# A mixture-of-experts layer: the first step's weight copies moved ahead of the last search, and the shared expert's products dealt out anew

## What was changed

The shared products are taken one after the other from a list, so many at a time, where they were named by tile and range. Ahead of the first search 17 of the 32 stand instead of 14. The job `sgu` 0 comes ahead of `table` in the list of jobs, which moves it, the table and the loop's PSUM banks by one. VectorE's first weight copy stands ahead of its fourth `find_rows`, ScalarE's ahead of the second `rows_turned`, and GpSimd's ahead of the fourth gather.

```diff
-    jobs += [("router", "act"), ("count", "dve"), ("rank", "dve"), ("loads", "dve"), ("pos", "dve"), ("bstart_col", "dve"), ("bstart_row", "dve"), ("table", "dve")]
-    jobs += [(("sgu", m), ("act", "dve")[m % 2]) for m in range(4)]
+    jobs += [("router", "act"), ("count", "dve"), ("rank", "dve"), ("loads", "dve"), ("pos", "dve"), ("bstart_col", "dve"), ("bstart_row", "dve"), (("sgu", 0), "act"), ("table", "dve")]
+    jobs += [(("sgu", m), ("act", "dve")[m % 2]) for m in range(1, 4)]
...
-            for n in range(AHEAD):
+            for n in range(AHEAD - 1):
                 gather(n, n, n)
             pool.wait_ge(tables_ready, 1)
...
             move_down(0)
+            gather(AHEAD - 1, AHEAD - 1, AHEAD - 1)
...
             shared_gate(1)
+            move_second(0)
             rows_turned(1, 1)
-            move_second(0)
             silu(0)
...
             pick_rows(3)
+            move_first(0)
             find_rows(3, 3)
             pick_rows(AHEAD)
-            move_first(0)
             shared_up(1)
...
+            shared_left = [(m, k) for m in range(TT) for k in range(KT)]
+
+            def shared_products(n):
+
+                for _ in range(n):
+                    m, k = shared_left.pop(0)
+                    at = (m // 2 + 2 * (m % 2)) * P
+                    if k == 0:
+                        start_job(("sgu", m))
+                    mm = pe.matmul(bank(("sgu", m)), sgu_w[:, k, at:at + P], u2T[:, k], start=(k == 0), stop=(k == KT - 1))
+                    if k == KT - 1:
+                        end_job(mm)
...
             pe.wait_ge(shared_in[0], 16)
-            shared_product(0, range(5))
+            shared_products(5)
...
             end_job(mm)
+            shared_products(1)
             pe.wait_ge(less_ready, 1)
             product("rank", lambda k: ones_b[:], lambda k: less_b, dst=bank("rank")[:, 0:P], tiles=1)
-            shared_product(0, range(5, 6))
+            shared_products(1)
...
-            shared_product(0, range(6, KT - 1))
+            shared_products(3)
             pe.wait_ge(over_ready, 2)
             product("table", lambda k: id_cols[:, k:k + 1], lambda k: over[:, k], dst=bank("table")[0:1, 0:TABLE], tiles=2)
-            shared_product(0, range(KT - 1, KT))
-            shared_product(1, range(6))
+            shared_products(7)
...
             find(0)
-            shared_product(1, range(6, KT))
-            shared_product(2, range(3))
+            shared_products(4)
             find(1)
-            shared_product(2, range(3, 7))
+            shared_products(4)
             find(2)
-            shared_product(2, range(7, KT))
-            wait_emptied(pe, "router")
+            shared_products(1)
             wait_emptied(pe, "bstart_row")
             turn_rows(0, 0, 16)
-            shared_product(3, range(KT))
+            shared_products(2)
+            find(3)
+            shared_products(4)
             turn_rows(1, 1, 16)
-            find(3)
             pe.wait_ge(tables_ready, 1)
+            wait_emptied(pe, ("sgu", 0))
             gate_up(0, 0, pe.value_load(copies_thru[0:1, 0:1], min_val=1, max_val=TABLE))
             wait_emptied(pe, ("sgu", 1))
             wait_emptied(pe, ("sgu", 2))
+            wait_emptied(pe, ("sgu", 3))
```

## The program it belongs to

```python
def _moe(u, router_w, router_b, exp_w_gu, exp_w_down, shared_w_gu, shared_w_down):
    scores = jax.nn.sigmoid((u @ router_w).astype(jnp.float32))
    _, idx = lax.top_k(scores + router_b.astype(jnp.float32), TOP_K)
    s_sel = jnp.take_along_axis(scores, idx, axis=-1)
    wts = (s_sel / jnp.sum(s_sel, axis=-1, keepdims=True) * ROUTED_SCALE).astype(u.dtype)
    routed = lax.map(lambda a: _routed_experts(a[0], a[1], a[2], exp_w_gu, exp_w_down), (u, idx, wts))
    return routed + _swiglu(u, shared_w_gu, shared_w_down)
```

## The kernel as it stood

| | before |
|---|---|
| median of three runs | 1271.04 us |
| profiled execution, its own time | 1271.9 us |
| its span | 1270.2 us |
| TensorE matmul busy | 1212.5 us (95%) |
| VectorE busy | 672.9 us (53%) |
| ScalarE busy | 516.3 us (41%) |
| GpSimd busy | 308.7 us (24%) |
| mean DMA rate over the span | 241 GB/s |

### Its profile

One profiled execution on the slowest core, in us unless ns is written; L12 is line 12 of the kernel. 1 busy time (PEld: TensorE's weight loads), 2 busy tenths in 40 slices (PEclk: granted clock), 3 DMA queues, 4 the chain that ended last, 5 costly groups with the idle time before them and its releaser, 6 DMA issues.

```text
span 1270.2 us, 20862 instructions
## 1 busy us (share of the span) xinstructions
PE 1212.5 (95%) x5969; PEld 704.9 (55%) x5970; DVE 672.9 (53%) x1132; ACT 516.3 (41%) x600; POOL 308.7 (24%) x326
## 2 busy tenths in 40 slices
PE   5899999999999999988799999999999999999894
PEld 5688887777888888764334334334334334333332
DVE  4542447568553586865434444444544455455337
ACT  5572224754412323231334444444444445545301
POOL 1000000000000000013245445445445446556400
PEclk9798999999999999999899999999999999999988
DMA  9522302233372674636878888888888889999296
GB/s 339 167 73 75 117 1 72 81 114 133 106 242 78 242 250 144 233 134 238 340 265 315 333 313 320 337 307 329 323 299 317 331 317 370 399 416 403 68 401 282
DMA packets 84512, 305.51 MB, mean 241 GB/s; under 512 B 12876, under 2 KB 16180, under 8 KB 61944
## 3 DMA queue, kind: packets, MB, share of 16 engines
q1 hardware_dynamic: 64792, 262.91, 56.0%
q0 software_dynamic: 14752, 33.59, 7.3%
q10 hardware_dynamic: 4928, 8.49, 1.9%
HBM read 292.88 MB, written 31.99 MB: 256 GB/s over the span
## 4 chain that ended last, share of the span: by engine, by line
PE 90%; DVE 4%; DMA 3%; ACT 2%; issue 1%; SPq 0%; DVEq 0%; POOLq 0%; POOL 0%; ACTq 0%
PE psum L1604 32%; PE psum L1837 27%; PE psum L1878 13%; PE psum L1826 4%; PE psum L1577 2%; PE psum L1751 2%; DMA slots<-expert_rows 1%; PE psum L1706 1%; PE psum L1901 1%; PE psum L1637 1%; PE psum L1817 1%; PE psum L1866 1%; DMA ring<-in_ada_w 1%; PE psum L1892 1%; PE psum L1695 1%
## 5 line engine op out<-in xcount | busy, mean ns | idle before, releaser
L1837 PE MATMUL psum<-w_now,xT 128*64 128x512 f32 x1600 | 354.7, 596 | 8.2 <-DVE w_now L1471 8.2
L1837 PEld LDWEIGHTS psum<-w_now,xT 128*64 128x64 f32 x1600 | 108.9, 138 | 211.4 <-issue 211.4
L707 POOL COPY w_now<-stage 128x2048 f32 x79 | 148.3, 1894 | 268.7 <-issue 215.1
L1878 PE MATMUL psum<-w_now,mask 128*64 128x512 f32 x784 | 176.4, 592 | 0.0
L977 ACT ACTIVATE w_now<-stage 128x2048 f32 x79 | 147.7, 1906 | 42.1 <-issue 39.6
L458 DVE TENSOR_TENSOR w_lo<-ring,w_hi 128x1024 fp32r<-128x1024 f32 x80 | 94.5, 1222 | 87.2 <-ACT w_hi L451 85.4
L1604 PE MATMUL psum<-uT_hi,w_hi 128*128 128x512 f32 x352 | 139.3, 396 | 1.1 <-DVE w_lo L458 1.1
L1604 PE MATMUL psum<-uT_hi,w_lo 128*128 128x512 f32 x352 | 137.0, 389 | 0.0
L1604 PE MATMUL psum<-uT_lo,w_hi 128*128 128x512 f32 x352 | 136.9, 389 | 0.0
L451 ACT ACTIVATE w_hi<-ring 128x1024 fp32r<-128x1024 f32 x80 | 82.7, 1056 | 120.0 <-PE psum L1604 60.4
L984 ACT ACTIVATE sel<-psum 128x256 f32<-128x256 f32 x50 | 19.2, 384 | 269.6 <-PE psum L1837 269.6
(11 more groups left out here) (325 smaller groups left out, 1650.8 us busy)
## 6 DMA issues: line engine op xcount, KB each, us to landing
stage<-in_exp_w_gu SPq DMA_DIRECT2D x106, 1024.0 KB
stage<-in_exp_w_down SPq DMA_DIRECT2D x53, 1024.0 KB, 7.5
ring<-in_w_in SPq DMA_DIRECT2D x56, 512.0 KB, 5.0
ring<-in_ada_w SPq DMA_DIRECT2D x32, 512.0 KB, 4.8
slots<-expert_rows SPq DMA_DIRECT2D x16, 1024.0 KB, 18.6
ring<-in_ada_w SPq DMA_DIRECT2D x4, 1024.0 KB, 13.3
scale_w<-in_ada_w SPq DMA_DIRECT2D x4, 1024.0 KB, 14.7
ring<-in_w_branch_b SPq DMA_DIRECT2D x8, 512.0 KB, 5.5
```

The costliest lines, as they stand in the source:

```text
L707: pool.tensor_copy(w_now[:, q, 4:6], staged(turns[q] + STAGES - 1, 4, 2)).then_inc(dn_moved, 1)
L1837: mm = pe.matmul(moe_bank(GU)[at, :], xT[:, s % 2, k, at], gu_part(q, k), start=(k == 0), stop=(k == KT - 1))
L1878: mm = pe.matmul(moe_bank(Y0 + g)[at, :], hT[:, j, at], dn_part(q, j, g), start=(j == 0), stop=(j == 1))
```

## Measured

The edit saved 0.86% of the run time.

The changed kernel takes 1261.29 us (median of five runs, 1257.31 to 1262.52) against 1271.04, which is 9.75 us less by the medians. Over all runs the ratio is 0.9914, with a 95% interval from 0.9895 to 0.9932; of 1271.04 that is 10.9 us less, with 8.6 to 13.3 for the interval.

What follows compares the result with a forecast made beforehand. It took a chain, not one engine, to bound the stretch from routing to the first routed step, and TensorE the loop behind; 10.2 plus about half of 1.5 made 11 us off 1271, so 1260.0 us, range 1257.5 to 1263.5.

Steps and rivals of the forecast that it cites:

- The wait lay on the path: From routing to the end: only the first of 1,600 gate/up products waits, 8.2 us, so the first step's gain reaches the end.
- The forecast risk: In the loop: starting 10 us sooner, it overtakes the expert weights, about 1274 us; chance 0.02 slower by over 0.2%.
- The start, 10.2 us earlier: First gate/up product: TensorE reaches it near 600 and the copies let it start at about 600.4, 10.2 us earlier.
- the wait: Ahead of the first gate/up product: TensorE waits 8.22 us, to 610.63, for VectorE's first weight copy.
- three shared products moved ahead of the first search: TensorE's order: three of 18 shared products move into waits ahead of the first search, 2.7 us.
- VectorE's earlier selections: Selections come about half a microsecond sooner, since the first shared product no longer waits for the router's bank.
- a new wait ahead of the third search: On TensorE, ahead of the third search: a new wait of 0.5 to 1 us appears.
- the step that failed: Ahead of the first gate/up product: VectorE's copy, 5.36 us beside GpSimd's, ends and sets the start at about 600.4.
- The clock: First gate/up product, 8.57 us against 7.06 for the next: up to 1.5 us more if the clock no longer sags.

## Afterwards

### Why the prediction was right

**The main cause.** The kernel gained because TensorE's first gate/up product (a group of 32 matmul records) no longer waits 8.22 us for VectorE's first weight copy. In VectorE's program that copy stood behind the result of the fourth search, and in TensorE's program that search stood behind eight shared products. Before the change, TensorE did these products while VectorE stood for 7.64 us:

```profile
594.28 7.03 PE L1751 MATMUL psum<-ring 128*128 128x512 f32 x16
...
602.46 0.17 DVE L1459 COPY got<-psum 128x6 f32<-128x6 f32 x1 [7.64 <-PE psum L1817]
```

With the three copies moved and nothing else, the kernel took 1260.82 us against 1271.22, and TensorE went from its last search into that product with no wait; the whole change took 1261.29 against 1271.04. The medians do not tell these two apart.

**The wait lay on the path, and the loop handed the gain on.** The prediction read this from the fact that of 1,600 gate/up matmuls only the first group had waited. It held: from the second step's gate/up product to the last step's down products it was 578.25 us before and 578.26 after. The forecast risk, that a loop started earlier would overtake the expert weights and end near 1274 us, did not come: after the change TensorE waits for no weights in the loop.

**The start, 10.2 us earlier.** The prediction let the first gate/up product start 10.2 us sooner. Measured from the moment ScalarE begins on the router's scores, because the mixer ahead of it differs by up to 4 us between single profiles, the start came at 48.70 us before and at 38.17 after, 10.5 sooner. On TensorE's side the prediction had four terms, and they measured: 8.2 for the wait, as forecast; 2.3 instead of 2.7 for three shared products moved ahead of the first search, into waits there; 0.68 instead of half a microsecond for VectorE's earlier selections (the first search begins 21.05 us behind the scores instead of 21.73, and the first shared product's wait of 0.78 us for the router's bank is gone, as forecast); less 0.71 for a new wait ahead of the third search, forecast at 0.5 to 1. Together that is 10.5. (The 2.3: from the start of the first search to the end of TensorE's work ahead of the gate/up product it was 18.75 us before and 17.12 after, 0.71 of that the new wait.) A wait of 1.79 us ahead of the first search was not foreseen. Seven shared products there run in 6.28 us instead of 7.97 (the granted clock was 0.53 and 0.62 in the two stretches from 576 to 580 us before, and 1.00 after), so TensorE is done sooner and stands until VectorE's selection; the selection set that moment anyhow.

**What sets the start: the step that failed.** The prediction put TensorE's own arrival near 600 and let VectorE's copy, slowed because GpSimd copies at the same time, set the start at 600.4. The copy does end close to the start, 599.69 against 599.84, but by coincidence. With GpSimd's copy put behind VectorE's, VectorE ends at 596.96 and the product starts 38.13 us behind the scores instead of 38.17. TensorE's own queue sets the start, and the slowed copy costs nothing here. That the forecast of 10.2 us lies so near the measured 10.5 is luck, since it was taken from the wrong one of two ends that fall 0.15 us apart.

**The clock: half a term too small.** The first gate/up product took 8.57 us behind the wait, and 7.09 after the change. The prediction booked half of these 1.5 us, in case the clock no longer sagged, and all of it came. The granted clock before the change, in stretches of the wait, which ended at 610.63, and behind it (the length, busy time and instructions of each engine, then the granted clock, DMA share, GB/s):

```profile
606.00:608.00 2.00, 0.00 (x0) 0.00 (x0) 2.00 (x2) 1.17 (x1) 2.00 (x2) 0.71 1.03 436
608.00:610.00 2.00, 0.00 (x0) 0.00 (x0) 2.00 (x1) 0.00 (x0) 1.41 (x1) 0.50 1.02 420
610.00:612.00 2.00, 1.37 (x4) 0.59 (x6) 1.08 (x2) 0.00 (x0) 0.00 (x0) 0.50 1.03 434
612.00:614.00 2.00, 2.00 (x8) 0.65 (x6) 0.00 (x0) 0.00 (x0) 0.00 (x0) 0.58 0.96 406
```

and after it, where TensorE comes from work:

```profile
600.00:604.00 4.00, 4.00 (x20) 1.47 (x20) 1.87 (x6) 0.95 (x1) 1.22 (x2) 1.00 0.82 268
```

At 0.50 it is the lower of the clock's two levels, 1.2 GHz, and at 1.00 the upper, 2.4. The Trainium skill, page "TensorE: Matmul & The Clock Gate", part 1, lists these two levels as the two states of the array's clock; the stretches of 0.50 and 1.00 agree.

**The sum.** A time of 1260.0 us was forecast, 11 us less than before, and 1261.29 was measured. The second step's gate/up product comes 12.0 us earlier (58.79 to 46.77 behind the scores). The span is 10.6 shorter: the kernel's last group of products on TensorE, the last sum of slots, took 8.83 us instead of 7.13, and the mixer, which no edit touched, happened to end 0.3 us sooner. The medians differ by 9.75. So part of the closeness is luck too: the start and the clock came out 0.3 and 0.75 us better than booked, and a loss of 1.7 that was not in the sum outweighed this. The slower last sum is the clock again: behind the same wait of 2.45 us the granted clock was 0.50 and 0.67 in the two stretches from 1238 to 1242 us after the change, and 1.00 all through that sum before it. Whether this comes with the change stays open: there is one profile of the kernel before, and all five later kernels show 8.66 to 8.83.

**The two parts overlap.** By the start of the second step's gate/up product the three copies moved alone gain 9.85 us, and the new dealing of the shared products alone gains 5.63 (1264.35 us), which would add up to 15.5; together they gain 12.0. Both break the same chain, the copy behind the search and the search behind the products. Moving the fourth search ahead of the last eight shared products, one line and nothing else, gained 7.4 us there and took 1263.13 us. On top of the copies the dealing brings 2.2 us in the traces, by the 2.3 and 0.68 less 0.71 named above; the medians are too coarse to show that. No run moves VectorE's copy without ScalarE's and GpSimd's, so what it brings by itself is not shown.

### What to carry to other kernels

When an engine waits for another that had itself been idle, follow the order of that other engine's program: here the copy's data had been at hand for at least 9.9 us (moved ahead, it ran that much earlier without a wait for them), and only a search in front of it, which it did not need, held it back. Two changes that break one chain at two links do not add up, so measure each alone, and look for the link that comes next (ScalarE's copy, when only the search was moved). A slow operation that ends just when its user is ready may be free, as VectorE's copy beside GpSimd's was here; take its slowness away before counting it.

### What the runs showed that was not expected

A shorter wait cost more clock than a longer one. With the new dealing alone TensorE waited 3.70 us and its next gate/up product took 9.75 us, 2.7 over the usual 7.06; before the change it waited 8.22 us and the product took 8.57, 1.5 over. The stretches show where the slow time fell. Before the change the granted clock had fallen well before the wait ended at 610.63 (0.71 from 606 to 608 us, 0.50 from 608 to 612), and was at 0.58 from 612 to 614. With the dealing alone it was still 0.82 on average over the 4 us that end with the wait, and then 0.50 and 0.60 in the first and the second 3 us of the product, so that more of the slow time fell on work. With only the fourth search moved, waits of 0.26 and 1.10 us cost no clock at all (it stayed at 1.00 from 600 to 610 us, and each half of the product took 3.65 us), and a wait of 2.45 us ahead of the last sum cost nothing in the one profile before the change and 1.7 us in the one after. Each of these is a single profile.

In these runs VectorE paid more than GpSimd for copying at the same time: two copies of 128x2048 take VectorE 2.36 us with GpSimd idle and 5.39 beside it, and GpSimd 4.72 beside VectorE's copies and 3.99 behind them, with shorter VectorE work alongside for the first 1.0 us. Copy by copy, before the change, GpSimd's took 1.88 and 2.88 us and VectorE's 2.53 and 2.91; the medians over all 79 copies are 1.88 and 1.23. GpSimd's first copy began 0.44 us ahead and ran at its usual time, and each later copy took longer, as if the two engines took turns. Ahead of the loop no run has VectorE start first, so it is not shown that VectorE always pays more. The Trainium skill, page "GPSIMD Engine Reference", section "Key points", says that GpSimd shares its SBUF interfaces with VectorE, and that it contends there with VectorE instructions that run in a two-port mode or take two inputs from SBUF. The slowed copies agree with contention; no run here shows which mode they run in.
